# Chunk scan of a two-layer encoder: half-width weights for two products, one product interleaved with another, and a new order on four engines

## The chip, the cores and the metric

The kernel runs on one core of one Trainium2 chip. The metric is the device time of one execution in microseconds. Before the change three runs took 3280.17, 3280.55 and 3282.45 us; the median is 3280.55 us.

## What is computed

Two layers of a streaming encoder are computed for one prompt of 1024 frames and one running stream of 64 frames, with 1024 channels. Layer 0 is a gated linear recurrence and a convolutional feed-forward block, layer 1 is RWKV-7 time mixing and another feed-forward block. The change touches only the recurrence of the time mixing. Per head (16 heads of 64 channels) and frame it is

```
def step(s, inp):                                   # s: (64 values, 64 keys)
    r_t, w_t, k_t, v_t, aa_t, bb_t = inp            # aa = -kk, bb = kk * a
    sa = jnp.einsum('bhij,bhj->bhi', s, aa_t)
    s = s * w_t[:, :, None, :] + sa[..., None] * bb_t[:, :, None, :] + v_t[..., None] * k_t[:, :, None, :]
    return s, jnp.einsum('bhij,bhj->bhi', s, r_t)
```

and then a group norm over each head's 64 channels, a bonus term and a gate. kk is the key after a scale, divided by its norm over the head.

## The kernel before

Channels lie on the 128 partitions and frames along the free dimension. The dense layers (line 1169) are computed as three products of split weights and inputs for each tile; between the projections and the output projection of layer 1 stands the chunk scan, which is the part that is changed.

The scan cuts 1088 frames into 17 chunks of 64. A tile of 128 partitions holds two heads (h = 0, 1), one in each half of the partitions. With eight such tiles and three batches of 6, 6 and 5 chunks there are 24 jobs. `interval(job)` is written once for each engine and is called for job = -3 to 24. In one interval five jobs are at different stages: `k` (job + 3) has its keys normed, `p` (job + 2) is prepared, `l` (job + 1) is inverted, `s` (job) is solved and linked to the state, and `n` (job - 1) has its group norm. Every engine works through its own fixed list of steps; a step waits on semaphores (`held` on TensorE, `wait_ge` elsewhere) and the instructions queued behind it wait with it.

The work of one job runs as follows.

- **Prepared (p).** VectorE's `scan` sums the log decays, ScalarE's `decay_in` and `growth` make exponentials of it, and VectorE's `removal` and GpSimd's `receptance` write the two planes of AR. The planes of BK hold the taken key grown by the decay and the grown key: `taken_key`, `grown_key` and `grown_taken` on GpSimd, and `grown_half` on VectorE, which writes the lower half of the partitions to a plane of its own. Plane 3 is an identity. TensorE's `value_turn` transposes the values (ScalarE's `values` copies them to UV). TensorE's `products` multiplies BK with AR into PSUM banks 3 and 4, four chunks and then the rest; VectorE's `masked` copies that to G. `key_turn` multiplies BK with the identity, ScalarE's `keys` copies it to G, and `lower` multiplies AR with BK for the inverse.
- **Inverted (l).** The inverse of a 64x64 triangular matrix is grown by doubling: `near`, `powers`, `one_more`, `seed`, and then for k = 2 to 5 the round of TensorE's `left_times(k)`, VectorE's `mask(k)`, TensorE's `grow(k)`, and the copies `grown` on VectorE and `turned` on ScalarE. `spread` multiplies G with the values for the right-hand side, which ScalarE's `spread_out` copies, as `turned_removal` does for the other half.
- **Solved and linked (s).** `solved` multiplies the inverse with both right-hand sides; ScalarE's `solved_values` and `solved_keys` copy the results; `fresh_state`, `moves_and_left` and `fresh_out` use them. `link(i)` carries the state from chunk to chunk, with VectorE's `state(i)` between two links.
- **Normed (n).** `means` and `variances` are sums over a head on TensorE, as are `key_squares` for k and `bonus_sums` for p; all four write bank 2 in turn, and each waits for the reader of the one before. ScalarE's `group_ln` and `group_exp`, and `norm_ln` and `norm_exp` for the keys, make inverse square roots from a logarithm and an exponential. GpSimd's `normed`, `with_bonus` and `gated` finish the rows, which SP stores.

The sums are products with 384 columns for the whole batch, all others have 64 or 128 columns per chunk and head. A product reads one half of the partitions and writes one half of PSUM's; with 64 rows and 64 columns of weights it takes one of four corners of the array. In `products` and `key_turn` one product has weights of 64 rows and 128 columns: two neighbouring planes of BK, starting at plane h (`both`, line 1513), so the results of head 1 come in another order than those of head 0, and the two heads write banks 3 and 4. A product in 32-bit floats is two records in the trace.

The line numbers in the trace are those of helpers: 1356 is every product of the scan, 478 every ScalarE instruction, 1049 every GpSimd instruction of the scan, 1614, 1619, 1624 and 1629 those of VectorE.

Of the kernel before, what the change touches and what calls it, by code (L numbers as in the profile page):

```python
# [156 lines left out]
SLOTS = 4  # L157
# [11 lines left out]
def build(nc, io):  # L169
    ctx = ExitStack()  # L170
    with ctx:
# [141 lines left out]
        def _(sp):  # L313
# [92 lines left out]
            def interval(job):  # L406

                if job + 4 < JOBS:
                    f, b = divmod(job + 4, NB)
                    if job >= -1:  # L410
                        sp.wait_ge(*t.at("k_g", 4 * (job + 2)))
                        sp.wait_ge(*t.at("k_bonus", job + 2))
                    for tile, j in ((LW, 0), (KK, 4), (AA, 1), (RR, 3), (VV, 5)):
                        load(b, f, tile, j, f"dma_in{b}")
                if 0 <= job < JOBS:
                    f, b = divmod(job, NB)
                    if job:

                        sp.wait_ge(*t.at(f"dma_m{b}", f))
                    load(b, f, GG, 2, f"dma_pq{b}")  # L420
                    if b == NB - 1:
                        sp.dma_start(SIN[:, :], io["wkv"][f]).then_inc(*t.made("dma_sin"))
                if job >= 1:
                    f, b = divmod(job - 1, NB)
                    a, z = BATCHES[b][0] * CHUNK, BATCHES[b][1] * CHUNK
                    sp.wait_ge(*t.next("k_out"))
                    sp.dma_start(scrm[f][:, a:z], GG[:, a:z]).then_inc(*t.made(f"dma_m{b}"))
                    if b == NB - 1:

                        sp.wait_ge(*t.next("k_s", NCH))  # L430
                        for q in range(2):
                            dst = io["wkv_out"][q][f]
                            sp.dma_start(dst, SE[q][:, :]).then_inc(*t.made("dma_state"))
# [38 lines left out]
        def _(act):  # L472
# [284 lines left out]
            def interval(job):  # L757
# [125 lines left out]
                def keys():  # L883

                    if has_p:
                        act.wait_ge(*t.next("k_tb", 2))
                        run(G[:, pa:pz, :, 2 * CHUNK:].rearrange("p n h c -> p h n c"),
                            PS[:, 3:5, 0:(pz - pa) * CHUNK].rearrange("p h (n c) -> p h n c", c=CHUNK), ACT.Copy, "k_bkt", own=False)
# [7 lines left out]
                turned_removal()  # L896
                key_factor()
                scaled_key()
                solved_keys()
                solved_values()  # L900
                key_square()
                decay_in()
                centred_square()
                growth()
                turned(1)
                group_ln()
                values()
                turned(2)
                norm_ln()
                group_exp()  # L910
                norm_exp()
                turned(3)
                affine()
                keys()
                turned(4)
                outputs_y()
# [25 lines left out]
        def _(pool):  # L942
# [108 lines left out]
            def interval(job):  # L1051
# [46 lines left out]
                def grown_taken():  # L1098

                    if has_p:  # L1100
                        pool.wait_ge(*t.at("k_ez1", job + 3))
                        pool.wait_ge(*t.at("k_b", job + 3))
                        tt(BK[HALF[0], pa:pz, 0, :], chunks(X2[HALF[0], lo:hi]), chunks(Z1[HALF[0], lo:hi]), ALU.mult, "k_bk", own=False)
# [35 lines left out]
                gated()  # L1139
                near_left()  # L1140
                unit_plus()

# [13 lines left out]
        def _(pe):  # L1156
# [177 lines left out]
            def interval(job):  # L1334
# [62 lines left out]
                def spread():  # L1397

                    if not has_l:
                        return  # L1400
                    held(("k_mc", mc * (inv + 1)), ("k_vt", 2 * inv + 2))
                    for i in range(la, lz):
                        for h in range(HEADS):
                            mul(tile(7, 1 - h, i - la), G[HALF[1 - h], i, h, 0:CHUNK], UV[HALF[1 - h], i, h, :],
                                "k_ra" if i == lz - 1 else None)

# [106 lines left out]
                def both(h, i):  # L1513

                    return BK[HALF[h], i, h:h + 2, :].rearrange("p s c -> p (s c)")

                def products(g):
# [4 lines left out]
                    if g == 0:  # L1522
                        held(("k_bk", q + 1), ("k_bkh", q + 1), ("k_bk1", q + 1), ("k_arr", q + 1), ("k_ar", q + 1), ("k_vt", 2 * q + 2),
# [3 lines left out]
                    for i in range(ga, gz):  # L1527
                        for h in range(HEADS):
                            mul(PS[:, 3 + h, (i - ga) * P:(i - ga + 1) * P], both(h, i),
                                AR[HALF[h], i, :, :].rearrange("p s c -> p (s c)"), "k_g" if i == gz - 1 else None)  # L1530
# [11 lines left out]
                def key_turn():  # L1542
# [4 lines left out]
                    for i in range(pa, pz):  # L1547
                        for h in range(HEADS):
                            mul(PS[:, 3 + h, (i - pa) * CHUNK:(i - pa + 1) * CHUNK], both(h, i), IST[HALF[h], :],
                                "k_tb" if i == pz - 1 else None)  # L1550

                def lower():

                    if not has_p:
                        return
                    held(("k_bkt", q + 1), ("k_eye", 1))
                    for i in range(pa, pz):
                        for h in range(HEADS):
                            mul(PAIR[HALF[1 - h], (i - pa) * P:(i - pa + 1) * P], AR[HALF[h], i, 0, :],
                                BK[HALF[h], i, 2 * h::3 - 2 * h, :], "k_l0" if i == pz - 1 else None)  # L1560

                powers()
                means()
                solved()
                seed()
                fresh_state()
                moves_and_left(2)
                fresh_out()
                variances()
                value_turn()  # L1570
                grow(2)
                link(0)
                key_squares()
                left_times(3)
                products(0)
                link(1)
                grow(3)
                products(1)
                bonus_sums()
                left_times(4)  # L1580
                link(2)
                key_turn()
                link(3)
                grow(4)
                link(4)
                lower()
                left_times(5)
                link(5)
                spread()
# [18 lines left out]
        def _(dve):  # L1608
# [250 lines left out]
            copy(BK[:, :, 3, :], IST[:, :].unsqueeze(1).to_broadcast([P, NCH, CHUNK]), "k_eye")  # L1859

            def interval(job):
# [74 lines left out]
                def grown_half():  # L1936

                    if has_p:
                        dve.wait_ge(*t.next("k_b"))
                        dve.wait_ge(*t.at("k_ez1", job + 3))  # L1940
                        tt(BK[HALF[1], pa:pz, 2, :], chunks(X2[HALF[1], lo:hi]), chunks(Z1[HALF[1], lo:hi]), ALU.mult, "k_bkh", own=False)

# [14 lines left out]
                def masked(g):  # L1957

                    if has_p:
                        ga, gz = groups(pb, 4)[g]  # L1960
                        dve.wait_ge(*t.next("k_g", 2))
# [37 lines left out]

                near()  # L2000
                scan()
                key()
                one_more()
                centred()
                weighted()
                grown(1)
                removal()
                reading()
                mask(2)
                transfer()  # L2010
                grown_half()
                grown(2)
                state(0)
                floor()
                mask(3)
                masked(0)
                grown(3)
                state(1)
                masked(1)
                state(2)  # L2020
                mask(4)
                state(3)
                grown(4)
                state(4)
                bonus()
# [151 lines left out]
```

## Time and profile before

| | |
|---|---|
| median of 3 runs | 3280.55 us |
| the profiled execution | 3280.81 us |
| its span, first to last instruction | 3279.0 us |
| TensorE busy | 3062.2 us (93%) |
| VectorE, ScalarE, GpSimd busy | 1616.7, 1136.1, 970.5 us |
| mean granted TensorE clock | 0.976 of full speed |
| first and last start of the scan's VectorE `scan` steps | 1709.0 and 2195.3 us |

The page gives busy time by engine and by group of instructions; a timeline gives each engine's instructions with the start, and in brackets the idle time just before and what ended it. Products overlap in the array and their ends are modelled, so the distance between starts tells what a product takes and not the length of its row. TensorE is PE in the rows, VectorE DVE, ScalarE ACT and GpSimd POOL; 64*128 stands for weights of 64 rows and 128 columns. In `PS<-AR,BK` the moving operand stands first and the weights second.

### The profile page before, as it was taken

What the parts mean: (1) busy time and instruction counts of PE and PEld (TensorE: products, weight loads), DVE (VectorE), ACT (ScalarE), POOL (GpSimd) and SP (SyncE); (2) the same over time, 40 slices, a digit from 0 to 9 for tenths busy, and PEclk for the clock granted to TensorE, in tenths of its full rate; (3) what the DMA queues carried; (4) which work ended last, traced back from release to release, by engine and by line L of the source; (5) the groups of instructions that cost most, each with busy time, mean ns of one, the idle gap of its engine ahead of it and who ended that gap; (6) DMA issues with size and microseconds to landing.
All of it is one profiled execution on the core that took longest, in us unless ns stands there. A gap on an engine that the chain in (4) does not pass through costs nothing.

```text
span 3279.0 us, 66238 instructions
## 1 busy us (share of the span) xinstructions
PE 3062.2 (93%) x28980; PEld 2951.2 (90%) x28980; DVE 1616.7 (49%) x1735; ACT 1136.1 (35%) x1363; POOL 970.5 (30%) x553
## 2 busy tenths in 40 slices
PE   6999799999999998899968999997899999999997
PEld 5899699999999998799967888886899999999997
DVE  5555564454444446402206666663365445444545
ACT  4633432212122223623325666664232222112222
POOL 1222222222222223313314545543122222222221
PEclk9999899999999999999989999998999999999998
DMA  3111111111111110332222222213111111111111
GB/s 101 44 34 43 33 33 46 46 46 46 46 39 46 46 46 33 139 126 85 93 93 59 69 63 69 61 43 95 42 33 46 46 40 45 46 46 46 46 40 68
DMA packets 87530, 185.63 MB, mean 57 GB/s; under 512 B 28896, under 2 KB 51936, under 8 KB 87264
## 3 DMA queue, kind: packets, MB, share of 16 engines
q1 hardware_dynamic: 80352, 154.73, 14.8%
q10 hardware_dynamic: 6912, 26.84, 2.0%
q8 instruction: 229, 3.75, 0.5%
q14 instruction: 37, 0.30, 0.0%
HBM read 145.01 MB, written 36.53 MB: 55 GB/s over the span
## 4 chain that ended last, share of the span: by engine, by line
PE 86%; DVE 6%; ACT 4%; POOL 2%; DMA 1%; issue 1%; SPq 0%; ACTq 0%; DVEq 0%; POOLq 0%
PE PS L1169 68%; PE PS L1356 12%; PE PS L1197 2%; PE PS L1291 2%; ACT T L478 1%; DVE T L1614 1%; DVE G L1614 1%; DVE X L1614 1%; ACT L478 1%; DVE T L1624 1%; ACT UV L478 1%; POOL WL L949 1%; PE PS L1220 1%; ACT WH L478 1%; DMA scratch<-T 1%
## 5 line engine op out<-in xcount | busy, mean ns | idle before, releaser
L949 POOL TENSOR_TENSOR WL<-RAW,WH 128x1024 fp32r<-128x1024 f32 x204 | 498.2, 2442 | 1562.9 <-ACT WH L478 1558.9
L1169 PE MATMUL PS<-HH,WH 128*128 128x364 f32 x3312 | 737.6, 331 | 36.7 <-POOL HL L949 12.9
L1169 PE MATMUL PS<-HH,WL 128*128 128x364 f32 x3312 | 736.8, 331 | 0.0
L1169 PE MATMUL PS<-HL,WH 128*128 128x364 f32 x3312 | 733.3, 330 | 0.0
L1169 PEld LDWEIGHTS PS<-HH,WH 128*128 128x128 f32 x3312 | 577.4, 189 | 42.9 <-POOL WL L949 19.7
L1169 PEld LDWEIGHTS PS<-HH,WL 128*128 128x128 f32 x3312 | 581.5, 189 | 0.0
L1169 PEld LDWEIGHTS PS<-HL,WH 128*128 128x128 f32 x3312 | 578.5, 189 | 0.0
L1614 DVE TENSOR_TENSOR X<-PS,X 128x1092 f32<-128x1092 f32 x224 | 290.2, 1295 | 279.8 <-PE PS L1169 275.2
L1624 DVE SCALAR_TENSOR_TENSOR T<-T,FP 128x1092 f32<-128x1092 f32 x192 | 414.0, 2156 | 6.8
L478 ACT ACTIVATE WH<-RAW 128x1024 fp32r<-128x1024 f32 x204 | 216.5, 1061 | 366.4 <-PE PS L1169 344.1
L478 ACT ACTIVATE T<-PS 128x1092 f32<-128x1092 f32 (+1 forms) x125 | 135.3, 1083 | 595.2 <-PE PS L1169 555.9
L1629 DVE COPY T<-FP 128x2 f32<-128x2 f32 x96 | 17.3, 181 | 642.3 <-ACT T L478 642.3
L1169 PE MATMUL PS<-PH,WH 128*128 128x364 f32 x1344 | 298.3, 330 | 18.0 <-ACT T L478 7.8
L1169 PE MATMUL PS<-PL,WH 128*128 128x364 f32 x1344 | 298.3, 330 | 0.0
L1169 PE MATMUL PS<-PH,WL 128*128 128x364 f32 x1344 | 298.1, 330 | 0.0
L1169 PEld LDWEIGHTS PS<-PH,WH 128*128 128x128 f32 x1344 | 233.7, 189 | 22.8 <-issue 9.5
L949 POOL TENSOR_TENSOR PL<-T,PH 128x1092 fp32r<-128x1092 f32 x56 | 144.4, 2579 | 316.0 <-ACT PH L478 314.9
L1169 PEld LDWEIGHTS PS<-PH,WL 128*128 128x128 f32 x1344 | 235.3, 189 | 0.0
L1169 PEld LDWEIGHTS PS<-PL,WH 128*128 128x128 f32 x1344 | 233.7, 189 | 0.0
L478 ACT ACTIVATE PH<-T 128x1092 fp32r<-128x1092 f32 x56 | 62.6, 1118 | 378.7 <-DVE T L1614 377.6
L1614 DVE TENSOR_TENSOR T<-T 128x1092 f32<-128x1092 f32 x98 | 144.3, 1472 | 43.9 <-ACT T L478 37.9
L478 ACT ACTIVATE T<-T 128x1092 f32<-128x1092 f32 x61 | 68.2, 1118 | 245.7 <-DVE T L1624 245.5
(169 smaller groups left out, 3532.1 us busy)
## 6 DMA issues: line engine op xcount, KB each, us to landing
RAW<-weights SPq DMA_DIRECT2D x204, 512.0 KB, 3.2
scratch<-T ACTq DMA_DIRECT2D x34, 546.0 KB, 2.9
scratch<-SR ACTq DMA_DIRECT2D x14, 546.0 KB, 2.9
X<-xT SPq DMA_DIRECT2D x8, 546.0 KB, 8.4
yT<-HF SPq DMA_DIRECT2D x8, 546.0 KB, 2.8
T<-scratch_m SPq DMA_DIRECT2D x8, 512.0 KB, 4.0
LW<-scratch SPq DMA_DIRECT2D x16, 192.0 KB, 2.4
KK<-scratch SPq DMA_DIRECT2D x16, 192.0 KB, 2.9
```

What stands on the lines that cost most here:

```text
L478: act.activation(out, in_, func, bias=bias, scale=scale).then_inc(*t.made(event, n))
L949: pool.tensor_tensor(out, full, hi, ALU.subtract).then_inc(*t.made(event))
L1169: mm = pe.matmul(acc[:, j, :], a, b[:, j * CW:(j + 1) * CW], start=(i == 0 and q == 0), stop=(i == len(blocks) - 1 and q == 2))
L1197: mm = pe.matmul(acc[:, j, :], a[:, k, :], b[:, k, j * CW:(j + 1) * CW], start=(k == 0 and i == 0), stop=(k == KT - 1 and i == 2))
L1220: pe.matmul(ACC[m % 2][:, j, :], ONES, T[:, 3, j * CW:(j + 1) * CW], start=True, stop=False)
L1291: mm = pe.matmul(acc[:, j, :], w, x[:, k, j * CW + c:(j + 1) * CW + c], start=(k == 0 and i == 0), stop=(k == KT - 1 and i == 5))
L1356: mm = pe.matmul(out, lhsT, rhs, start=first, stop=True, skip_group_check=True)
L1614: dve.tensor_tensor(out, a, b, op).then_inc(*t.made(event, n))
L1624: dve.scalar_tensor_tensor(out=out, in0=a, scalar=s, in1=b, op0=op1, op1=op2).then_inc(*t.made(event, n))
L1629: dve.tensor_copy(out, a).then_inc(*t.made(event))
```

## The change

BK has three planes in place of four. `grown_taken` on GpSimd covers all 128 partitions and `grown_half` on VectorE goes away. `products` and `key_turn` issue four products for each chunk in place of two: weights of one plane and one head (64x64), the first plane of both heads, then the second, so that each of the four goes to another corner. They count the semaphores `k_g` and `k_tb` twice as often. `lower` and `spread` become one step that alternates between them. The steps of all four engines are put in another order; the steps themselves and their waits are otherwise as before.

```diff
-SLOTS = 4
+SLOTS = 3
...
@@ SP
-                        sp.wait_ge(*t.at("k_g", 4 * (job + 2)))
+                        sp.wait_ge(*t.at("k_g", 8 * (job + 2)))
...
@@ ScalarE, keys()
-                        act.wait_ge(*t.next("k_tb", 2))
+                        act.wait_ge(*t.next("k_tb", 4))
...
@@ ScalarE, the order
                 turned_removal()
+                decay_in()
                 key_factor()
+                centred_square()
+                solved_values()
+                solved_keys()
                 scaled_key()
-                solved_keys()
-                solved_values()
-                key_square()
-                decay_in()
-                centred_square()
                 growth()
                 turned(1)
                 group_ln()
+                turned(2)
+                group_exp()
                 values()
-                turned(2)
+                key_square()
+                affine()
+                turned(3)
                 norm_ln()
-                group_exp()
                 norm_exp()
-                turned(3)
-                affine()
                 keys()
+                outputs_y()
                 turned(4)
-                outputs_y()
                 spread_out()
                 turned(5)
...
@@ GpSimd
-                        tt(BK[HALF[0], pa:pz, 0, :], chunks(X2[HALF[0], lo:hi]), chunks(Z1[HALF[0], lo:hi]), ALU.mult, "k_bk", own=False)
+                        tt(BK[:, pa:pz, 0, :], chunks(X2[:, lo:hi]), chunks(Z1[:, lo:hi]), ALU.mult, "k_bk", own=False)
...
                 with_bonus()
-                gated()
                 near_left()
                 unit_plus()
+                gated()
...
@@ TensorE, products(g)
-                        for h in range(HEADS):
-                            mul(PS[:, 3 + h, (i - ga) * P:(i - ga + 1) * P], both(h, i),
-                                AR[HALF[h], i, :, :].rearrange("p s c -> p (s c)"), "k_g" if i == gz - 1 else None)
+                        for s in range(2):
+                            for h in range(HEADS):
+                                mul(tile(3 + h, (h + s) % 2, i - ga, P), BK[HALF[h], i, s, :],
+                                    AR[HALF[h], i, :, :].rearrange("p s c -> p (s c)"), "k_g" if i == gz - 1 else None)
...
@@ TensorE, key_turn()
-                        for h in range(HEADS):
-                            mul(PS[:, 3 + h, (i - pa) * CHUNK:(i - pa + 1) * CHUNK], both(h, i), IST[HALF[h], :],
-                                "k_tb" if i == pz - 1 else None)
+                        for s in range(2):
+                            for h in range(HEADS):
+                                mul(tile(3 + h, (h + s) % 2, i - pa), BK[HALF[h], i, s, :], IST[HALF[h], :],
+                                    "k_tb" if i == pz - 1 else None)
...
@@ TensorE, in place of lower() and spread()
+                def lower_and_spread():
+
+                    if has_p:
+                        held(("k_bkt", q + 1), ("k_eye", 1))
+                    if has_l:
+                        held(("k_mc", mc * (inv + 1)), ("k_vt", 2 * inv + 2))
+                    for i in range(6):
+                        if has_p and pa + i < pz:
+                            for h in range(HEADS):
+                                mul(PAIR[HALF[1 - h], i * P:(i + 1) * P], AR[HALF[h], pa + i, 0, :],
+                                    BK[HALF[h], pa + i, 0::2, :], "k_l0" if pa + i == pz - 1 else None)
+                        if has_l and la + i < lz:
+                            for h in range(HEADS):
+                                mul(tile(7, 1 - h, i), G[HALF[1 - h], la + i, h, 0:CHUNK], UV[HALF[1 - h], la + i, h, :],
+                                    "k_ra" if la + i == lz - 1 else None)
...
@@ TensorE, the order
+                means()
                 powers()
-                means()
                 solved()
                 seed()
-                fresh_state()
+                variances()
                 moves_and_left(2)
                 fresh_out()
-                variances()
+                grow(2)
+                fresh_state()
+                left_times(3)
+                link(0)
                 value_turn()
-                grow(2)
-                link(0)
-                key_squares()
-                left_times(3)
-                products(0)
                 link(1)
                 grow(3)
+                link(2)
+                products(0)
+                key_squares()
+                left_times(4)
+                link(3)
                 products(1)
                 bonus_sums()
-                left_times(4)
-                link(2)
+                grow(4)
                 key_turn()
-                link(3)
-                grow(4)
                 link(4)
-                lower()
                 left_times(5)
                 link(5)
-                spread()
+                lower_and_spread()
                 grow(5)
...
@@ VectorE, masked(g)
-                        dve.wait_ge(*t.next("k_g", 2))
+                        dve.wait_ge(*t.next("k_g", 4))
...
@@ VectorE, the order (grown_half is gone)
+                scan()
                 near()
-                scan()
-                key()
+                centred()
                 one_more()
-                centred()
-                weighted()
                 grown(1)
                 removal()
+                mask(2)
+                key()
                 reading()
-                mask(2)
+                grown(2)
                 transfer()
-                grown_half()
-                grown(2)
+                mask(3)
                 state(0)
+                state(1)
+                weighted()
+                state(2)
+                grown(3)
+                masked(0)
                 floor()
-                mask(3)
-                masked(0)
-                grown(3)
-                state(1)
+                mask(4)
                 masked(1)
-                state(2)
-                mask(4)
                 state(3)
+                bonus()
                 grown(4)
                 state(4)
-                bonus()
                 mask(5)
                 state(5)
```

## Rows read from the trace of the kernel before

**Rows 1.** The page's chain that ended last, shares of the span by line.

```profile
PE PS L1169 68%; PE PS L1356 12%; PE PS L1197 2%; PE PS L1291 2%; ACT T L478 1%; DVE T L1614 1%; DVE G L1614 1%; DVE X L1614 1%; ACT L478 1%; DVE T L1624 1%; ACT UV L478 1%; POOL WL L949 1%; PE PS L1220 1%; ACT WH L478 1%; DMA scratch<-T 1%
```

**Rows 2.** Windows, three scan intervals: PE, PEld, DVE, ACT, POOL busy, PEclk, DMA.

```profile
1962.51:1983.71 21.20, 20.12 (x562) 17.12 (x558) 14.05 (x29) 14.46 (x27) 10.41 (x11) 1.00 0.26 68
1983.71:2004.96 21.25, 20.24 (x596) 17.38 (x593) 14.47 (x28) 14.20 (x27) 12.93 (x13) 1.00 0.25 73
2004.96:2026.17 21.21, 19.96 (x600) 17.14 (x598) 14.24 (x29) 14.25 (x27) 9.67 (x11) 1.00 0.19 57
```

**Rows 3.** Waits from 1775 to 2205 us: total us, times, longest.

```profile
ACT G L478 <- PE PS L1356: 34.8, 20, 2.6
...
PE PS L1356 <- ACT UV L478: 9.4, 15, 0.7
...
PE PS L1356 <- DVE G L1614: 6.3, 20, 0.4
```

**Rows 4.** Timeline of PE in one interval: start, length, instruction, shape, count.

```profile
1963.71 1.53 PE L1356 MATMUL PS<-RA,MT 64*64 64x128 f32 x24
...
1966.70 0.92 PE L1356 MATMUL PS<-UV,G 128*64 128x64 f32 x24 [0.69 <-ACT UV L478]
1967.55 0.33 PE L1356 MATMUL PS<-G,W 64*64 64x128 f32 x2
...
1968.47 0.60 PE L1356 MATMUL PS<-G,W 64*64 64x128 f32 x8
...
1973.66 1.16 PE L1356 MATMUL PS<-AR,BK 64*128 64x128 f32 x16
...
1976.17 0.72 PE L1356 MATMUL PS<-AR,BK 64*128 64x128 f32 x8 [0.39 <-DVE G L1614]
1976.82 0.54 PE L1356 MATMUL PS<-X,CO 64*64 64x384 f32 x2
1976.83 0.56 PE L1356 MATMUL PS<-M,G 64*64 64x64 f32 x12
...
1977.84 1.55 PE L1356 MATMUL PS<-IST,BK 64*128 64x64 f32 x24
...
1980.33 0.33 PE L1356 MATMUL PS<-BK,AR 64*64 64x128 f32 x2
...
1981.69 0.57 PE L1356 MATMUL PS<-M,G 64*64 64x64 f32 x14
...
1982.33 0.75 PE L1356 MATMUL PS<-UV,G 64*64 64x64 f32 x20
1983.06 0.80 PE L1356 MATMUL PS<-MT,B 64*64 64x64 f32 x20
```

**Rows 5.** Groups of PE from 1965.19 to 1965.81 us: busy us, mean ns, idle.

```profile
L1356 PE MATMUL PS<-B,NI 64*64 64x64 f32 x20 | 0.8, 223 | 0.0
```

**Rows 6.** Timeline of ACT in the same interval.

```profile
1963.45 0.71 ACT L478 ACTIVATE X<-AA,PP 128x384 f32<-128x384 f32 x1
...
1965.28 0.49 ACT L478 ACTIVATE W<-PS 128x384 f32<-128x384 f32 x1 [0.62 <-PE PS L1356]
1965.67 0.98 ACT L478 ACTIVATE UV<-PS 64x384 f32<-64x384 f32 x2
...
1974.26 1.28 ACT L478 ACT_TABLE_LOAD   x1
1975.56 0.52 ACT L478 ACTIVATE Q<-Q 128x384 f32<-128x384 f32 x1
1975.98 0.51 ACT L478 ACTIVATE X<-X 128x384 f32<-128x384 f32 x1
...
1979.47 0.81 ACT L478 ACTIVATE G<-PS 128x768 f32<-128x768 f32 x1 [1.57 <-PE PS L1356]
```

**Rows 7.** Instructions on BK from 1700 to 2250 us: min/median/max ns, starts, forms.

```profile
L1049 POOL TENSOR_TENSOR BK<-KK,Z x24: 988/1317/1327, 1714.5 to 2201.3; 128x384 f32<-128x384 f32 x16, 128x320 f32<-128x320 f32 x8
...
L1049 POOL TENSOR_TENSOR BK<-X,Z x24: 852/1301/1311, 1716.9 to 2203.4; 64x384 f32<-64x384 f32 x16, 64x320 f32<-64x320 f32 x8
```

More of the change, by code:

```diff
@@ L1395, in bonus_sums @@
                         sums(X3[:, pa * CHUNK:pz * CHUNK], "s_bon", "k_bonus", q + 1)
[L1397 to L1402, printed above, removed]
-                        for h in range(HEADS):
-                            mul(tile(7, 1 - h, i - la), G[HALF[1 - h], i, h, 0:CHUNK], UV[HALF[1 - h], i, h, :],
-                                "k_ra" if i == lz - 1 else None)
                 def solved():
@@ L1511, in grow @@
                             mul(tile(5, 1 - h, i - la), B[HALF[1 - h], i - la, :], MT[HALF[1 - h], i, :], end, False)
-                def both(h, i):
-                    return BK[HALF[h], i, h:h + 2, :].rearrange("p s c -> p (s c)")
                 def products(g):
@@ L1522, in products @@
                     if g == 0:
-                        held(("k_bk", q + 1), ("k_bkh", q + 1), ("k_bk1", q + 1), ("k_arr", q + 1), ("k_ar", q + 1), ("k_vt", 2 * q + 2),
+                        held(("k_bk", q + 1), ("k_bk1", q + 1), ("k_arr", q + 1), ("k_ar", q + 1), ("k_vt", 2 * q + 2),
                              *([("k_pp", job + 1)] if has_s else []))
@@ L1547, in key_turn @@
                     for i in range(pa, pz):
-                        for h in range(HEADS):
-                            mul(PS[:, 3 + h, (i - pa) * CHUNK:(i - pa + 1) * CHUNK], both(h, i), IST[HALF[h], :],
-                                "k_tb" if i == pz - 1 else None)
[L1552 to L1560, printed above, removed]
+                        for s in range(2):
+                            for h in range(HEADS):
+                                mul(tile(3 + h, (h + s) % 2, i - pa), BK[HALF[h], i, s, :], IST[HALF[h], :],
+                                    "k_tb" if i == pz - 1 else None)
@@ L1858, in _ @@
             dve.wait_ge(*t.at("dma_const2", 3))
-            copy(BK[:, :, 3, :], IST[:, :].unsqueeze(1).to_broadcast([P, NCH, CHUNK]), "k_eye")
+            copy(BK[:, :, SLOTS - 1, :], IST[:, :].unsqueeze(1).to_broadcast([P, NCH, CHUNK]), "k_eye")
             def interval(job):
@@ L1934, in removal @@
                         stt(AR[:, pa:pz, 0, :], chunks(X1[:, lo:hi]), -1.0, Z2[:, pa:pz, 0:CHUNK], ALU.mult, ALU.mult, "k_ar", own=False)
[L1936 to L1941, printed above, removed]
                 def weighted():
```

## The prediction

> **What bounds the kernel now.** I read the page first, then the windows, the waits, and the timelines of TensorE, ScalarE and GpSimd over one interval. The change touches the chunk scan alone, so the first question is how much time that is. In the chain of waits the scan's products (line 1356) have 12% against 68% for the dense layers (line 1169) [rows 1]. The scan is a pipeline of 24 jobs, each of 6, 6 or 5 chunks, and in a full interval one job is linked, one inverted and one prepared. An interval takes 21.2 us whichever job has five chunks [rows 2]; 22 of them are full (jobs 0 to 21). In one, TensorE is busy 20.1 us, VectorE 14.3, ScalarE 14.3, GpSimd 9.7 to 12.9, at full granted clock [rows 2].
>
> So TensorE looks like the bound. But its 20.1 us count the tail of every product, and the timeline must be read by starts. A pair of products with 64 columns takes about 0.07 us (spread: 20 records, ten pairs, from 1982.33 to 1983.06), one with 128 columns 0.115 (1967.55 to 1968.47, eight pairs) [rows 4]. The array works as four corners of 64x64. Products in other corners cost nothing beside these: in that 128-column stretch the 64-column products run in between, and the long sums at 1976.82 start together with products at 1976.83 [rows 4]. The rest are waits: on ScalarE's values (0.69 us at 1966.70) and on VectorE's masked G (0.39 at 1976.17), 9.4 and 6.3 us over some twenty intervals [rows 3, 4]; and since a 64-column product is drawn 0.22 us long [rows 5] though the next pair starts 0.07 later, each costs some 0.15 us more than its idle time shows. ScalarE in turn waits 34.8 us for the key turn [rows 3]. The stage is a loop through engines, not one full engine.
>
> **The change part by part.** *Narrow weights.* Now G's products use weights of 128 columns: 1.16 us for four chunks and 0.72 for two; turning the keys takes 1.55 [rows 4]. Afterwards they are twice as many products of half the width, one in each corner. For G I take the pace of the interleaved 128-column stretch: six chunks by two pairs by 0.115 = 1.38 us, 0.5 less. For the key turn I take the seed's products, which already run in four corners: 40 records of 64 columns, 20 in each of two such rows, in a window of 0.62 us [rows 5], so 48 in 0.72, 0.83 less. The trace has no 128-column products in all four corners; the bounds are the 1.38 and, if the corners of one row half took turns, 2.76.
>
> The Trainium skill (TensorE: Matmul & The Clock Gate, section "Wait — 56ns, not 53.3ns?") speaks against this: starts never come closer than about 25 ns, however narrow the product. By it the 96 records of both blocks take 2.4 us instead of 2.1, and the sum below would be 3230. The trace disagrees: 40 records in 0.6 us are 15 ns each [rows 5].
>
> *Lower product beside the values' side.* The lower product takes 1.36 us (1980.33 to 1981.69), the spread 0.73 for five chunks, 0.88 for six [rows 4]. They use different corners, so interleaved they cost the longer one: 0.8 less. All three edits take 2.1 us from TensorE's order in an interval.
>
> *The new order gives some of it back.* The sums (means, variances, bonus) now stand ahead of blocks that use the same corners, so they no longer run beside them: some 0.65 us each, 2.0 together. What the order buys is other work in place of waits: variances stand where TensorE waited for values, several products between products(0) and products(1). TensorE's own order without any wait is then eleven 64-column blocks at 0.7, three 128-column ones at 1.36, G 1.38, two state blocks at 0.85 (1966.70 to 1967.55), three exposed sums 2.0, links about 0.9: 17.8 us.
>
> *ScalarE.* Each logarithm now stands alone between exponentials, so four table loads fall in an interval where two did: 1.28 us each, and the next instruction starts 0.02 us behind [rows 6]. That is 2.6 us more on an engine with 14.3 of 21.2 busy [rows 2]. I don't cost it at nothing: ScalarE's queue is in order and closes the loop that I expect to end last. From the first solved product to ScalarE's first copy of it 1.57 us (1963.71 to 1965.28) [rows 4, 6]. Then its queue up to the turned keys, for six chunks: values' halves 1.00, W 0.39, scaled key 0.60, growth 0.43, turned(1) 0.45, load 1.30, group_ln 0.43, turned(2) 0.45, load 1.30, group_exp 0.43, values 1.00, square 0.43, affine 0.62, turned(3) 0.45, load 1.30, norm_ln 0.45, load 1.30, norm_exp 0.43, keys 0.81: 13.6 us, from the spacing of starts (0.42 for a plain one, 1975.56 to 1975.98; with scale and bias from memory 0.71 long, of which 0.1 lies beside the next) [rows 6]. Waits inside it, by laying the other engines' rows beside: 0.4 (values for its product, norm_ln for floor). Behind it on TensorE: lower 1.36, grow(5), means and powers, with a little overlap 2.05, and solved again. 1.57 + 14.0 + 0.05 + 3.4 = 19.0 us. TensorE with VectorE comes to nearly the same: 17.8 plus about 1.1 of waits (W's copy 0.35, state(0) 0.3, masked(0) 0.5) is 18.9. Both loops are close, so neither can slip unseen.
>
> *GpSimd and VectorE.* The half of the grown key that VectorE made goes to GpSimd: one VectorE instruction less, and GpSimd's own covers 128 partitions instead of 64. GpSimd's instruction takes 0.99 to 1.33 us for 128 partitions and 0.85 to 1.31 for 64 [rows 7], so I price the widening at nothing, its ends being -0.3 and +0.5; the cover is that TensorE reaches products(0) some 0.3 us after it. key() moves behind mask(2), so grown_key, taken_key, grown_taken and normed follow it in a row, 3.1 to 3.7 us before the last. gated goes behind near_left and unit_plus, and so behind three GpSimd instructions of about 1 us; SP's store of its result and the loads queued behind that move by as much, with an interval in hand. The dropped plane of BK removes no transfer.
>
> *Sum.* 19.0 is for three jobs of six chunks. One always has five; the loop then loses one sixth of some blocks, 0.3 to 0.9 us, but other loops hold it: I take 0.4, so 18.6. 21.2 - 18.6 = 2.6 us by 22 is 57, and about 1 in the half-filled intervals at the ends. The profiled execution took 3280.81 us (span 3279.0); less 58 is 3222.8. It lies 0.26 above the median of the runs, so 3222.5, said as 3223. An interval anywhere from 18.1 to 19.3 is the same case: 3210 to 3238.
>
> **The rivals.** *A wait takes the place of those removed.* GpSimd's row behind key(): at its slow durations (1.3, and more while VectorE reads two operands from the same memory) k_bk and normed come 0.7 us later, products(0), affine and everything behind them on ScalarE with them, and VectorE's masked(0) then delays products(1). The interval is 19.9: 1.3 by 22, 29 us, 3252. For it: both sides show long durations where they meet [rows 7]. Against: grown_half, one of those that meet, is gone.
>
> *The loops have more slack than my walk gives.* Then TensorE's own 17.8, less 0.4, is the interval: 3.8 by 22 is 84, 3197. Against: ScalarE's row is full.
>
> *The narrow weights don't do what they say.* If the corners of a row half took turns, G costs 2.76 and the key turn 1.44, 2.1 us more: 20.7, 11 us gained, 3270. Against: rows 5.
>
> *Slower: ScalarE keeps its waits.* It idles 6.9 us of 21.2 now [rows 2]. With 2.6 more of loads the interval is 16.9 plus what idle time remains; from 4.3 on the change loses. The place is group_exp and norm_exp with their loads ahead of values and keys: what reaches values late makes products(0) late, this floor, this norm_ln, within one interval. With 5.5 us of idle left it is 22.4, 26 us more: 3307. For it: 1.7 us of idle an interval is a wait for TensorE ahead of the keys [rows 3], and a loop keeps such waits. Against: the loads can start before the data come, as they do now.
> The Trainium skill (ScalarE: Activation LUTs, section "What ACT_TABLE_LOAD costs") puts 2.66 us on each switch, a drain beside the load; by it four switches add 5.5 us to the loop, 24.1, and the time is 3345. The trace disagrees with the 0.02 us behind a load [rows 6].
>
> **How the numbers follow.** Forecast 0.53, GpSimd's wait 0.22, more slack 0.10, no four corners 0.05, ScalarE's waits 0.10. About 0.2% (6.5 us) is what a measurement tells from no change. Of the ScalarE case 0.01 and of the 3270 case and its neighbours 0.02 fall within it: faster 0.88, within 0.03, slower 0.09. The range reaches past 3252 to 3262 and down to 3203; out of it lie the slower case, the narrow-weights case and most of the slack case.
>
> **What would show it.** Scan intervals of 18.1 to 19.3 us in the windows; G's products about 1.4 us and the key turn 0.7, with 64x64 weights; four table loads an interval; ScalarE busy 16.9 us of it. The keys' copy on ScalarE should end just before the lower product starts, with TensorE's wait there short. Wrong would be: long waits of TensorE at products(0), W's copy or the lower product, ScalarE's idle time above 4 us, or 128-column products in four corners at more than 0.15 us a pair.

## The result, and the profile after

The changed kernel takes 3259.48 us (median of 4 runs, 3257.27 to 3260.68) where the kernel before takes 3281.5 (the three runs above and one of 3283.75): a ratio of 0.993, 95% interval 0.9916 to 0.9943. It is faster by 22 us. The forecast was 58 us faster, so the sign and the outer range held and the size did not.

The chain by line looks as it did [rows 1]: the scan's products keep their 12%.

```profile
PE 85%; DVE 6%; ACT 4%; POOL 2%; issue 1%; DMA 1%; SPq 0%; ACTq 0%; DVEq 0%; POOLq 0%
PE PS L1169 69%; PE PS L1356 12%; PE PS L1197 2%; PE PS L1291 2%; ACT T L478 1%; DVE T L1607 1%; DVE G L1607 1%; DVE X L1607 1%; DMA scratch<-T 1%; ACT L478 1%; ACT UV L478 1%; DVE T L1617 1%; POOL WL L949 1%; PE PS L1220 1%; ACT WH L478 1%
```

The windows of three intervals in a row show where to look (columns as in [rows 2]). Before, an interval took 21.2 us whatever job it held. Now one takes 19.05, the next 20.52, the third 22.19, and TensorE's busy time differs by only 0.9 us between them.

```profile
1954.82:1973.87 19.05, 17.96 (x606) 15.61 (x602) 13.42 (x27) 16.99 (x31) 10.28 (x11) 1.00 0.24 59
1973.87:1994.39 20.52, 18.36 (x642) 15.95 (x642) 13.24 (x26) 16.59 (x29) 11.54 (x13) 1.00 0.24 71
1994.39:2016.58 22.19, 18.86 (x634) 16.45 (x632) 13.02 (x27) 16.67 (x30) 10.91 (x13) 1.00 0.25 76
```

Over 21 intervals (from `powers` to `powers`, 1747.9 to 2179.4 us) the mean is 20.55 us; before it was 21.24. That is 14 us of the gain; in the profiled executions, whose spans differ by 23.5 us, another 1.9 lie ahead of these intervals and 7.1 behind them. The granted clock is 1.00 in the intervals of both. Outside them the traces have it at its lower level (0.50, 1.2 of 2.4 GHz) for 157 us before and 142 after, which is worth up to 8 us by an estimate (half of the difference). How much of those 9 us is the change's own is not shown.

TensorE's waits over the same stretch as [rows 3] name the loss: us in total, times, longest. The wait for solved values (9.4 us before) is all but gone; a wait for W has come. In front now stands idle time that no semaphore ended (`issue`). Before, that row was one stall of 0.4 us.

```profile
PE PS L1356 <- issue: 18.8, 28, 1.9
PE PS L1356 <- DVE G L1607: 9.7, 20, 0.6
PE PS L1356 <- ACT W L478: 6.7, 18, 0.5
PE PS L1356 <- DVE SS L1612: 2.6, 10, 0.3
```

ScalarE now waits less for the turned keys than in [rows 3]:

```profile
ACT G L478 <- PE PS L1356: 8.2, 9, 4.3
```

What a stall without a semaphore looks like is in TensorE's timeline: `fresh_state` breaks off after 8 records, waits 1.68 us for nothing that the profile shows, and goes on with the same operands.

```profile
1855.11 0.22 PE L1356 MATMUL PS<-MT,B 64*64 64x64 f32 x2
1855.26 0.45 PE L1356 MATMUL PS<-UV,G 128*64 128x64 f32 x8
1857.39 0.57 PE L1356 MATMUL PS<-UV,G 128*64 128x64 f32 x12 [1.68 <-issue]
```

I counted TensorE's instructions (weight loads, products, waits) from stall to stall: the distances are 512, 255, 513, 512, 1023, 257, 256, 1024, multiples of 256 but for one either way. Of 43.2 us idle in the 21 intervals 20.9 fall on one such grid; before it was 1.4 of 24.4. The page has a queue that carries instructions (packets, megabytes, share): 3.90 MB in 238 packets are 16.4 KB each, 64 bytes for each of 256 instructions; before there were 229.

```profile
q8 instruction: 238, 3.90, 0.5%
```

Such a packet starts at 1855.03, takes 0.90 us and lands at 1855.93; the stall above begins at 1855.71 and ends at 1857.39. So TensorE had used up one block of 256 before the next had come. It goes on 1.46 us after the landing; behind the other such stalls of 0.4 us and more it is 1.2 to 1.6 us. What fills this time no run shows. The Trainium skill (Runtime: NRT & Kernel Launch, section "Instruction fetch mechanics") says that instructions come in blocks of 16 KiB and that crossing from one to the next is mostly hidden. The trace agrees with the size and, for this kernel, not with the rest.

The narrow products themselves run as forecast in kind. G's products and the key turn (rows that answer [rows 4]) run in four corners; the masked G is still waited for:

```profile
1965.31 1.10 PE L1356 MATMUL PS<-AR,BK 64*64 64x128 f32 x32
...
1967.81 0.67 PE L1356 MATMUL PS<-AR,BK 64*64 64x128 f32 x16 [0.53 <-DVE G L1607]
...
1969.61 0.90 PE L1356 MATMUL PS<-IST,BK 64*64 64x64 f32 x46
```

On ScalarE there are four table loads in an interval, each still 1.28 us with the next instruction 0.02 us behind (as in [rows 6]); GpSimd's instructions on BK, 128 partitions for both now, are shorter than in [rows 7], 1.00 us at the median where they had 1.32 and 1.30.

```profile
1959.71 1.28 ACT L478 ACT_TABLE_LOAD   x1
1961.01 0.49 ACT L478 ACTIVATE Q<-PS 128x384 f32<-128x384 f32 x1
```

```profile
L1049 POOL TENSOR_TENSOR BK<-KK,Z x24: 859/998/1359, 1716.6 to 2186.3; 128x384 f32<-128x384 f32 x16, 128x320 f32<-128x320 f32 x8
L1049 POOL TENSOR_TENSOR BK<-X,Z x24: 857/997/1008, 1719.0 to 2188.2; 128x384 f32<-128x384 f32 x16, 128x320 f32<-128x320 f32 x8
```

### The profile page after: what moved, and what is told of

Read it like the earlier page. It is cut to its first block, busy times and chain, and to the rows that moved or that the text cites. A ratio compares the mean times of both kernels' runs of the same rounds, so it can differ in the third digit from the quotient of the medians.

```text
span 3255.5 us, 68404 instructions
## 1 busy us (share of the span) xinstructions
PE 3018.6 (93%) x30068; PEld 2918.6 (90%) x30068; DVE 1590.2 (49%) x1711; ACT 1183.9 (36%) x1403; POOL 972.6 (30%) x553
## 4 chain that ended last, share of the span: by engine, by line
PE 85%; DVE 6%; ACT 4%; POOL 2%; issue 1%; DMA 1%; SPq 0%; ACTq 0%; DVEq 0%; POOLq 0%
PE PS L1169 69%; PE PS L1356 12%; PE PS L1197 2%; PE PS L1291 2%; ACT T L478 1%; DVE T L1607 1%; DVE G L1607 1%; DVE X L1607 1%; DMA scratch<-T 1%; ACT L478 1%; ACT UV L478 1%; DVE T L1617 1%; POOL WL L949 1%; PE PS L1220 1%; ACT WH L478 1%
## 5 line engine op out<-in xcount | busy, mean ns | idle before, releaser
L1607 DVE TENSOR_TENSOR T<-T 128x1092 f32<-128x1092 f32 x98 | 144.6, 1476 | 43.5 <-ACT T L478 37.9
```

Of the source, the lines that this page charges most:

```text
L1607: dve.tensor_tensor(out, a, b, op).then_inc(*t.made(event, n))
```

## The experiments

The theory: the narrow weights add 96 TensorE instructions to an interval of six chunks (24 products of G and key turn become 48, and each 32-bit product is two weight loads and two products), and the instructions do not arrive as fast as the new order uses them up. Rivals: waits on semaphores and ScalarE's table loads hold the loop, and the stalls merely lie in time that would be lost anyway.

All runs in one table. "Instructions" are TensorE's in three intervals, counted in the program; "interval" is the mean of 21; "no semaphore" is the row `PE PS <- issue` from 1775 to 2205 us. These two are read from the one execution that was profiled (hybrid's, 3255.9 us, lies 3 above its median). The kernel before took 3281.5 to 3282.1 us as the median of each batch of runs, and the ratios below are against its own batch.

| run | us | instructions | interval | no semaphore |
|---|---|---|---|---|
| before | 3281.5 | 3546 | 21.24 | 0.4 |
| changed kernel | 3259.5 | 3818 | 20.55 | 18.8 |
| pos_good, pos_bad | 3264.8, 3281.8 | 3840 | 20.74, 21.69 | 25.6, 33.7 |
| scan91 (one run) | 3253.3 | 3818 | 20.28 | 18.6 |
| narrow | 3267.2 | 3818 | 20.69 | 4.8 |
| inter_only | 3274.6 | 3546 | 21.00 | 1.6 |
| order_only | 3265.1 | 3546 | 20.80 | 2.6 |
| wide | 3259.4 | 3546 | 20.50 | 3.6 |
| hybrid | 3252.9 | 3682 | 20.41 | 13.9 |
| after_nolog | 3261.4 | 3818 | 20.68 | 19.2 |
| wide_u33 | 3254.8 | 3546 | 20.28 | 4.7 |
| hyb_u33 | 3244.2 | 3682 | 19.95 | 11.4 |
| after_u33 | 3255.4 | 3818 | 20.58 | 22.9 |

**The same instructions at another place.** Satisfied waits are put into TensorE's list ahead of the scan, and in two of the runs at every third interval too, so that three intervals are exactly 15 blocks of 256 and every block falls on the same place each time. N is 113 in pos_good, 201 in pos_bad and 91 in scan91 (which has no pads inside the scan). The 2N waits of `pad(N)` are N instructions: pos_good's trace has 300 TensorE records more than the changed kernel's, 113 + 33 + 7 x 22.

```diff
+            def pad(count):
+                for _ in range(2 * count):
+                    pe.wait_ge(*t.at("dma_const", 2))
+            pad(N)
             for job in range(-3, JOBS + 1):
+                if job > 0 and job % 3 == 0:
+                    pad(33 if job == 3 else 22)
                 interval(job)
```

> The changed kernel, with waits that are already satisfied added on TensorE: 113 instructions once ahead of the scan, where TensorE waits for the first data anyway, and 33 and then 22 at the start of every third interval, so that three intervals have 3840 = 15 x 256 TensorE instructions instead of 3818 and every boundary of 256 instructions keeps its place in the code; the place is that of the changed kernel's fastest three intervals (60.5 us against 61.7 on average). Theory 1 (instructions arrive too late: the changed kernel's stalls without a waiting semaphore lie at multiples of 256 TensorE instructions, 16,384 bytes, and end about 1.4 us after such a packet of the instruction queue has landed): about 60.5 us in each three intervals plus what the added waits cost, so 3250 to 3262 us, and some 20 us less than the kernel with the other place. Theory 2 (the missing gain went into waits for W, G and the state and into ScalarE's table loads): the place changes nothing, the two kernels agree within 3 us.

> The same with 201 instructions ahead of the scan instead of 113, so that the boundaries keep the place of the changed kernel's slowest three intervals (63.3 us). Nothing else differs. Theory 1: 63.3 us in each three intervals, so 3270 to 3282 us, some 20 us above the other place. Theory 2: as the other place, within 3 us.

> The changed kernel with 91 added instructions (satisfied waits) ahead of the scan and none inside, so that the boundaries of 256 instructions visit places that the changed kernel's do not. Theory 1: three intervals take between 58 and 64 us according to the place, and stalls again lie at multiples of 256; the total within 10 us of the changed kernel. Theory 2: each three intervals as in the changed kernel at the same point of the scan, and the total within 2 us of it.

Measured: 3264.80 (3261.89 to 3265.45), ratio 0.994 [0.9924, 0.9957]; 3281.76 (3274.47 to 3285.47), ratio 0.9994 [0.9984, 1.0003]; and 3253.26 in one run. pos_good lies 3 us above the range that I gave it; the other two are where the theory has them. pos_good and pos_bad have the same work, the same waits and the same pads, and differ only in 88 instructions ahead of the scan: 17 us, 0.95 us in each interval. Their waits, pos_good's first:

```profile
PE PS L1356 <- issue: 25.6, 32, 3.1
PE PS L1356 <- ACT W L478: 7.0, 19, 0.5
PE PS L1356 <- DVE G L1614: 5.9, 14, 0.6
```

```profile
PE PS L1356 <- issue: 33.7, 36, 3.1
PE PS L1356 <- DVE G L1614: 10.4, 20, 0.6
PE PS L1356 <- ACT W L478: 5.1, 16, 0.5
```

The idle time without a semaphore grows by 8, and the wait for the masked G by 4.5 behind it. No theory of semaphores or loads lets a place in the list matter. That the supply of instructions limits this kernel is shown.

Not all of the 17 us is waiting, though. Over the 21 intervals of the traces pos_bad is 20 us longer, and half of that is busy time with the same products: 397.8 us against 387.5. Within them pos_bad's granted clock stands at its lower level (1.2 GHz) in five stretches, 20.5 us together, pos_good's in one of 6.8, the changed kernel's in none. Each stretch begins in a stall without a semaphore of 1.67 us or more, or at most half a microsecond behind it. Here are one stall of pos_bad, and the window of the stretch behind it (columns as in [rows 2]; the clock is 0.50):

```profile
1994.71 0.27 PE L1356 MATMUL PS<-UV,G 128*64 128x64 f32 x1 [1.67 <-issue]
```

```profile
1995.10:1998.50 3.40, 3.40 (x102) 3.40 (x103) 1.49 (x4) 0.80 (x2) 0.90 (x1) 0.50 0.02 5
```

Half of the 13.7 us more at the lower level, up to 7 us, is an estimate of what the clock adds here to the missing instructions.

**One part at a time.** wide is the change with the old wide weights (new order and interleave kept); narrow is the kernel before with the narrow weights alone; inter_only the kernel before with the interleave alone; order_only is wide with the lower product whole and then the values' side.

```diff
 wide, against the changed kernel:
-                        for s in range(2):
-                            for h in range(HEADS):
-                                mul(tile(3 + h, (h + s) % 2, i - ga, P), BK[HALF[h], i, s, :],
+                        for h in range(HEADS):
+                            mul(PS[:, 3 + h, (i - ga) * P:(i - ga + 1) * P], both(h, i),
...
                 state(1)
+                grown_half()
                 weighted()
 narrow, against the kernel before: the same lines the other way, and grown_half taken out
 inter_only, against the kernel before:
-                lower()
                 left_times(5)
                 link(5)
-                spread()
+                lower_and_spread()
```

> The changed kernel with the wide weights put back: two products of 128 weight columns instead of four of 64 for G and for the turned keys, the fourth plane of BK, and VectorE's half of the grown key (ahead of weighted). The new order and the interleaved lower product stay. TensorE has 1206, 1205, 1134 instructions in an interval as before, 96 fewer than the changed kernel. Theory 1: the array gets 1.3 us more work in an interval, but fewer and more slowly used instructions, so the stalls at the boundaries shrink from 1.0 us an interval to a few tenths: 3255 to 3268 us, near the changed kernel. Theory 2: nothing is given back, the 1.3 us stay on the path: some 25 us above the changed kernel, 3285 us.

> The kernel before with the narrow weights alone (its own order and its lower product kept): 96 TensorE instructions more per interval, and by the sum of the prediction 1.3 us less array time. Theory (TensorE is starved of instructions): the 1.3 us per interval are mostly given back as idle time without a semaphore at multiples of 256 instructions, 10 to 20 us of it in 21 intervals where the kernel before has 1.4; time 3262 to 3282. Rival (the narrow products pay in full and it is the order that loses): 3253, with no such idle time. Second rival (the corners take turns): the G and key-turn blocks are not shorter in the timeline.

> The kernel before with the interleave alone, at the place of the values' side; no instruction more or less. If the 0.8 us per interval come off the path: 3264. If another engine holds the loop (ScalarE's waits take it up): 3274 to 3282.

> The new order alone: wide weights, and the lower product whole, then the values' side whole, at the place where the change interleaves them. Against the run with wide weights, order and interleave (3259.4). If the interleave saves 0.8 us on the path: 3276 (17 us slower). If the copy of the keys or the solved values ends the loop, so that what is saved there is waited for elsewhere: 3256 to 3264.

Measured: wide 3259.36 (3259.03 to 3261.01), ratio 0.9928 [0.9912, 0.9945]; narrow 3267.16 (3264.21 to 3269.65), 0.9953 [0.9936, 0.9969]; inter_only 3274.62 (3271.6 to 3279.43), 0.9981 [0.9971, 0.999]; order_only 3265.12 (3263.16 to 3267.54), 0.995 [0.9933, 0.9967]. Alone the three parts bring 14.3, 6.9 and 16.4 us, 38 together; all at once they bring 22. wide has the changed kernel's time without any narrow product: in the new order the two sets of narrow weights together bring nothing. order_only lies in neither of the ranges that I gave it, 1 us above the nearer.

narrow says that the number of instructions alone is not enough: it has the changed kernel's 3818, and in the old order they seldom run out.

```profile
PE PS L1356 <- DVE G L1616: 12.2, 21, 0.7
PE PS L1356 <- ACT UV L478: 9.2, 14, 0.7
PE PS L1356 <- issue: 4.8, 13, 0.6
```

Here my expectation of 10 to 20 us of such idle time was wrong, though the time was in that theory's range. The interval is 0.55 us shorter, and the traces show where: from first to last start the key turn takes 0.71 us for 1.28, while G's products take 0.99 and 0.40 where they took 0.89 and 0.44, so G's narrow weights save nothing. The wait for the masked G doubled (6.3 to 12.2): VectorE's `masked(0)` starts 1.34 us after the first of G's products, before 1.24 (medians), so `products(1)` comes no sooner. The interleave is worth 6.9 us alone and 5.8 on the new order (order_only less wide), where 17 were expected: from the start of the lower product to the next `powers` it is 2.86 us on average in order_only and 2.56 in wide, 0.30 saved.

**Half of the narrow weights.** hybrid is wide with narrow weights for the key turn alone.

```diff
-                        for h in range(HEADS):
-                            mul(PS[:, 3 + h, (i - pa) * CHUNK:(i - pa + 1) * CHUNK], both(h, i), IST[HALF[h], :],
...
+                        for s in range(2):
+                            for h in range(HEADS):
+                                mul(tile(3 + h, (h + s) % 2, i - pa), BK[HALF[h], i, h + (h + s) % 2, :], IST[HALF[h], :],
```

> The change with wide weights for G and narrow ones for the key turn only: 48 TensorE instructions more per interval than with wide weights, for 0.83 us of array time. If half of the added instructions starve TensorE less than all: 3243 to 3252, with under 10 us of idle time without a semaphore in 21 intervals. If what the narrow weights save is always waited for elsewhere: 3257 to 3262.

Measured: 3252.85 (3247.78 to 3256.48), ratio 0.9908 [0.9891, 0.9924]. It gains 6.5 us on wide, with half of the added instructions; its idle time without a semaphore, 13.9, lies between 3.6 and 18.8, more than the "under 10" that I expected, and its time is 0.9 above the range. G's narrow weights on top cost 6.6 us.

**Two table loads fewer.** The logarithm of the key norms is replaced by a copy, and the bias of the exponential behind it is left out, so the keys are not normalized.

```diff
-                        run(X2[:, klo:khi], X2[:, klo:khi], ACT.Ln, "k_ln", scale=float(2 ** LNS), own=False)
+                        run(X2[:, klo:khi], X2[:, klo:khi], ACT.Copy, "k_ln", own=False)
...
```

> The changed kernel with the logarithm of the key norms replaced by a copy (and the bias of the exponential behind it left out), so that one of the two logarithms of an interval and with it two of four table loads go: 2.6 us less on ScalarE in each interval. The keys are not normalized. Theory of the prediction (ScalarE's row closes the loop at 19.0 us): time falls by 15 us or more, to 3244 or less. Rival (TensorE's own row holds the loop: its products, its waits for W and for the masked G, and its missing instructions): within 6 us of the changed kernel, 3253 to 3266.

Measured: 3261.38 (3260.48 to 3262.28), ratio 0.9939 [0.9922, 0.9955]: no gain, where the prediction's own loop through ScalarE asked for 15 us. ScalarE's busy time from 1775 to 2205 us falls from 345 to 292 us, and it waits instead, for VectorE's `floor` (X, 17.6 us in the changed kernel) and for the turned keys (G, 8.2):

```profile
ACT X L478 <- DVE X L1612: 43.4, 20, 2.7
...
ACT G L478 <- PE PS L1356: 34.1, 21, 5.3
...
PE PS L1356 <- issue: 19.2, 26, 2.0
```

**Fewer waits, three amounts of instructions.** In all three runs VectorE copies the upper half of the solved values beside ScalarE, so that W comes earlier, and G's products come as three and three chunks. wide_u33 has wide weights, hyb_u33 narrow ones for the key turn, after_u33 for both.

```diff
-                        for h in range(HEADS):
-                            run(UV[HALF[h], a:z, h, :], pair(z - a, 1, HALF[h]), ACT.Copy, "k_sae", own=False)
+                        run(UV[HALF[0], a:z, 0, :], pair(z - a, 1, HALF[0]), ACT.Copy, "k_sae", own=False)
...
+                def solved_half():
+                        dve.wait_ge(*t.at("k_w", 2 * job + 2))
+                        copy(UV[HALF[1], a:z, 1, :], pair(z - a, 1)[HALF[1]], "k_sae", own=False)
...
-                    ga, gz = groups(pb, 4)[g]
+                    ga, gz = groups(pb, 3)[g]
```

> New order and interleave with wide weights, and two waits taken out of TensorE's row: VectorE copies the upper half of the solved values beside ScalarE, so that W comes 0.45 us earlier, and G's products come as three and three chunks instead of four and two, so that the first masked G is 0.3 us shorter and starts 0.2 earlier. Against the run with wide weights (3259.4), where the two waits have 7.8 and 4.7 us in 21 intervals and a product's drawn tail hides some 0.15 us of each: 3240 to 3250 if TensorE's row holds the loop; 3256 to 3262 if another engine does.

> The same two waits taken out with narrow weights for the key turn only. Against hybrid (3252.9): 3235 to 3245 if the waits are on the path. If less waiting only makes the instructions run out more often, the idle time without a semaphore grows past 20 us in 21 intervals and the time stays at 3246 to 3256.

> The same two waits taken out of the changed kernel (all weights narrow, 48 TensorE instructions more per interval than hyb_u33). If the instructions that G's narrow weights add are the cost and their array time is worth 0.1 us (0.89 to 0.83 and 0.44 to 0.40 between first and last start): slower than hyb_u33 by 3 to 15 us, with more idle time without a semaphore. If the supply of instructions does not matter: equal to hyb_u33 or 2 us faster.

Measured: wide_u33 3254.81 (3252.48 to 3256.0), ratio 0.9916 [0.99, 0.9933]; hyb_u33 3244.20 (3242.7 to 3244.86), 0.9885 [0.9868, 0.9901]; after_u33 3255.37 (3253.82 to 3256.47), 0.9918 [0.9901, 0.9934]. The waits for W and the masked G are all but gone (2.1 us of them stay in after_u33). wide_u33 gains 4.6 us by it, between the two theories: VectorE's M, 5.4 us, is waited for in their place. hyb_u33 gains 8.7 and after_u33 4.1. hyb_u33 and after_u33 differ in the weights of G and in the half of the grown key that goes with them (VectorE's `grown_half` in hyb_u33, GpSimd's wider instruction in after_u33). Each has one stretch of 3.4 us at the lower clock in the scan. hyb_u33 first:

```profile
PE PS L1355 <- issue: 11.4, 22, 1.5
PE PS L1355 <- DVE M L1624: 6.4, 22, 0.7
```

```profile
PE PS L1355 <- issue: 22.9, 36, 2.4
PE PS L1355 <- DVE M L1621: 4.8, 18, 0.5
```

11.5 us more of idle time without a semaphore, and 11.2 us slower, in the middle of what was expected. hyb_u33 is the fastest version: 37.9 us under the kernel before in its batch (3282.1), 15.3 under the changed one.

## Why the prediction was wrong

The step that failed is the one under *narrow weights*, "0.5 less" for G and "0.83 less" for the key turn, with its total "All three edits take 2.1 us from TensorE's order in an interval". It priced the products by their time in the array and not by the instructions that must be there to start them. An interval is 20.55 us, 1.95 over the forecast 18.6.

- **The missing term.** 18.8 us idle in some 21 intervals are 0.9 us each. With the 0.15 us that a product's drawn tail hides at each of 28 stalls (0.2 an interval, an estimate from [rows 4, 5]) that is 1.1 of the 1.95. hyb_u33 against after_u33 and, with a part that is the clock's, pos_good against pos_bad show this by time.
- **G was mis-sized.** I set the drawn lengths, 1.16 and 0.72 [rows 4], against a pace without tails. From first to last start the wide products take 0.89 and 0.44 us, the narrow ones 0.83 and 0.40: 0.10 saved, not 0.5. For this 48 instructions are added. Even the 0.10 does not reach the path: from the first of G's products to the first behind `masked(0)` it is 2.49 us in wide and 2.53 in the changed kernel (medians), since `masked(0)`, 1.22 us long, starts no sooner. With the second group, 0.44 and 0.40, it is 2.93 in both. For the key turn it is 1.28 against 0.75: 0.53 saved, not 0.83, the same mistake.
- **The interleave** was read as 0.8 and is worth 0.30 on the path. With this the four terms make 2.3 us, more than the 1.95; what gives 0.35 back no run shows.
- **The array in four corners** was right: 48 records of the key turn in 0.75 us are 16 ns each, as [rows 5] had it, and the trace again disagrees with the floor of 25 ns (the Trainium skill, TensorE: Matmul & The Clock Gate, section "Wait — 56ns, not 53.3ns?"). The rival in which the corners take turns (2.76 for G) is out.
- **TensorE's row without stalls** came near: the shortest interval of each of the three kinds, in the changed kernel or in scan91, which has the same steps, is 19.8, 19.05 and 19.5 us, mean 19.45, where 18.9 less 0.4 was forecast; the three sizes above are more than the difference.
- **ScalarE** does not close the loop. Its busy time was right (16.6 to 17.0 us of an interval, 16.9 forecast), its loads behave as in [rows 6], but after_nolog takes two loads out and gains nothing. The 19.0 under the forecast was worked out from a loop that does not set the time. With it goes the rival that ends slower: ScalarE's waits were not kept, they shrank (G 34.8 to 8.2).
- **GpSimd's wait** (the 3252 rival) is out, although its time lies 7 us from the result: TensorE has no wait for GpSimd's BK among its waits from 1775 to 2205 us, and GpSimd's wider instruction is 0.3 us shorter.
- **The waits that I named for the new order**, W's copy 0.35 and masked(0) 0.5, are there: 0.32 and 0.46 us an interval. state(0) is 0.12 where I had 0.3.

What stays open: why the blocks come late in the new order and hardly in the old one with as many instructions (narrow). In the changed kernel's trace the packet starts late in the block before the long stalls: at the five of 1.2 us and more TensorE has begun 160 to 236 of that block's 256 instructions, at the median block 92. Such stalls seem to follow where TensorE waited for a semaphore and then ran through a dense stretch. That is a reading; no run tried it alone.

## What to carry to other kernels

Count an engine's instructions as well as its time: splitting a product into two narrow ones doubles what must be fetched, whatever it saves in the array, and where it saves little (G: 0.10 us for 48 instructions) the split only cost time here. When two blocks are compared, take both from first to last start. A row `<- issue` that appears on a full engine, at equal distances in its instruction count, is the sign to look for, and one run with the same code moved by some instructions tells it from a wait.

## What was not expected of the hardware

Moving the same instructions by 88 places changed the time by 17 us (3264.8 to 3281.8), and by 91 places ahead of the scan alone by 6 (one run, 3253.3). A TensorE without instructions stood up to 1.9 us in the changed kernel and 3.1 in the padded ones. Behind such stalls the granted clock fell to 0.50 five times in pos_bad's scan, though not behind those of the changed kernel. And GpSimd's multiplication over 128 partitions is no longer than one over 64: 1.00 us at the median in the changed kernel, 0.99 over 64 in hyb_u33 and 1.30 over 64 in the kernel before.
